# Token tile 0 of nine down units in groups of four 32-row matmuls

## The chip, the cores and the metric

The kernel runs on one core of one Trainium2 chip. The metric is device time in microseconds (us) of one launch, the median of the runs. An engine works through its own list of instructions in order; engines wait for each other by semaphores. The five lists are those of TensorE (PE; its weight loads, LDWEIGHTS, are listed as PEld), VectorE (DVE), ScalarE (ACT), GpSimd (POOL) and SyncE (SP, which here issues DMAs).

## What is computed

Two transformer blocks in float32 on 256 tokens of width 2048. The first mixes a gated linear attention with a gated convolution and ends in a feed-forward layer; the second has a dilated and a neighbourhood attention. The part that the change touches is the feed-forward layer's second product:

```python
h2 = rms_norm(x, g_ffn[l])
hid = jnp.square(jax.nn.relu(jnp.einsum('bsd,df->bsf', h2, w_ffn_up[l])))   # 2048 -> 8192
x = x + jnp.einsum('bsf,fd->bsd', hid, w_ffn_down[l])                       # 8192 -> 2048
```

## The kernel before

**Units and chunks.** All large products are cut into 80 units of one form: 256 tokens by 2048 contraction rows by 512 output columns. A unit is four chunks, numbered s = 0 to 319 through the program; a chunk is 512 contraction rows, that is four steps k of 128 rows. The list UNITS gives the order. In it the feed-forward layer is four quads, each of four units "up" and then four units "down"; the downs are numbered j = 0 to 15, j // 4 says which 2048 of the 8192 contraction rows a unit takes and j % 4 which 512 of the 2048 output columns.

**A product in three.** To keep float32 accuracy with fp32r operands, each operand is split into a high and a low part. A weight chunk arrives by DMA in raw (three buffers, SP's list, L513); ACT writes its high part to whi (L674), DVE its low part to wlo (L954). The activations lie transposed in SBUF in a set, setA for the downs, with contraction rows on the 128 partitions. For each step k and each tile t of 128 tokens `products` issues three matmuls of 128 rows, 128 token columns and 512 output columns: low by high (L1390), high by low (L1391), high by high (L1392). All add up in one PSUM bank, acc[u % 2][t]: two banks a unit, in two sets that take turns. A chunk is 24 matmuls, a unit 96.

**Banks.** PSUM has eight banks here: four acc and four side. The side banks go round robin over all other uses (transposes, attention scores and so on), in an order that `number` writes down once: the n-th use takes bank n % 4. Before use n, `take` makes PE wait until use n - 4 has been read, told by the semaphore s_read of that bank. During a down unit with j % 4 of 1, 2 or 3 nothing uses them: the last transposes of a quad (turn_up) are done in the first chunk of the unit with j % 4 = 0.

**After a unit.** The last matmul of each chunk counts s_mm up. When a down unit's last chunk is done, DVE's `post` adds its two banks, one after the other, to the running sum X1 in SBUF (L1097). DVE's list around that reads: the split of chunk s + 2, `post`, the split of chunk s + 3. ACT may overwrite whi for chunk s when s_mm shows that chunk s - 3 is done; SP loads raw again when DVE has split it.

**Attention scores.** In the second block `scores` (L1450, L1454) is the one place where matmuls of 64 rows stand side by side: head h on partitions 0 to 63 and head h + 1 on 64 to 127, each into a side bank of its own, 256 columns each. `values` (L1478) has matmuls of 128 rows by 256 columns. `zeros` (L1405) is a run of matmuls on a cleared buffer at the start of the program.

Of the kernel before, what the change touches and what calls it, by code (L numbers as in the profile page):

```python
# [135 lines left out]
    return []  # L136


def tmp_use(job, a):
    if job == "post" and UNITS[a][0] in ("q", "k", "r", "cc", "cb", "yb", "up", "q2", "k2", "y"):  # L140
        return [a]
    if job in ("turn_wo", "turn_x2"):
        return [a]
    return []


SN = {}
# [17 lines left out]
def number():  # L165
    order = []
    tmps = []
    for s in range(NS):
        for job, a in jobs(s):
            order += side_uses(job, a)  # L170
            tmps += tmp_use(job, a)
    for n, key in enumerate(order):
        SN[key] = n
    for n, u in enumerate(tmps):
        TN[u] = n
    return tmps
# [5 lines left out]
def two_block_program(nc, T, C, out):  # L182
# [8 lines left out]
    with ctx:  # L191
# [166 lines left out]
        def full(*key):  # L358
            n = SN[key]
            return s_full[n % 4], n // 4 + 1  # L360

        def seen(*key):
            n = SN[key]
            return s_read[n % 4], n // 4 + 1
# [4 lines left out]
        def evacuated(u):  # L369
            return s_ev[u % 2], 2 * (u // 2) + 2  # L370

        def split_done(s):
            return 4 * s + 4 if s < 4 else 13 + s
# [571 lines left out]
        def vector(e):  # L945
# [99 lines left out]
            def post(u):  # L1045
                nonlocal dv
                kind, j = UNITS[u]
                a0, a1 = acc[u % 2]
                ev = s_ev[u % 2]
                cols = slice(512 * j, 512 * j + 512)  # L1050
                if u < len(UNITS) - 1:
                    e.wait_ge(*mm_done(u))
                if kind in ("q", "k", "cc", "q2", "k2"):
                    rs = rstd[2] if kind in ("q2", "k2") else rstd[0]
                    e.wait_ge(s_rstd, 3 if kind in ("q2", "k2") else 1)
                    e.wait_ge(*tmp_free(u))
                    e.tensor_scalar(tmp_of(u)[:, 1, :], a1[:, :], rs[:, 1:2], None, ALU.mult).then_inc(ev, 1)
                elif kind == "v":
                    e.tensor_scalar(V[:, 1, cols], a1[:, :], rstd[0][:, 1:2], None, ALU.mult).then_inc(ev, 1)
                elif kind == "r":  # L1060
                    e.wait_ge(*evacuated(u))
                    e.wait_ge(s_ro, 1)
                    for t in range(2):
                        tm = tmp_of(u)[:, t, :]
                        e.scalar_tensor_tensor(out=tm, in0=V[:, t, cols], scalar=ro[:, t, j:j + 1], in1=tm, op0=ALU.mult,
                                               op1=ALU.mult).then_inc(s_rx, 1)
                elif kind == "ya":
                    e.wait_ge(*evacuated(UI["ga", j]))
                    for t in range(2):
                        g = GA[:, t, cols]  # L1070
                        e.tensor_tensor(g, acc[u % 2][t][:, :], g, ALU.mult).then_inc(ev, 1)
                elif kind == "cx":
                    e.wait_ge(*evacuated(u - 1))
                    for t in range(2):
                        tm = tmp_of(u - 1)[:, t, :]
                        e.scalar_tensor_tensor(out=tm, in0=acc[u % 2][t][:, :], scalar=rstd[0][:, t:t + 1], in1=tm,
                                               op0=ALU.mult, op1=ALU.mult).then_inc(ev, 1)
                elif kind == "cb":
                    e.wait_ge(*tmp_free(u))
                    e.wait_ge(s_cu, j + 1)  # L1080
                    for t in range(2):
                        e.scalar_tensor_tensor(out=tmp_of(u)[:, t, :], in0=acc[u % 2][t][:, :], scalar=rstd[0][:, t:t + 1],
                                               in1=tmp_of(u - 2)[:, t, :], op0=ALU.mult, op1=ALU.mult).then_inc(ev, 1)
                elif kind == "yb":
                    e.wait_ge(*evacuated(UI["gb", j]))
                    e.wait_ge(*tmp_free(u))
                    for t in range(2):
                        e.tensor_tensor(tmp_of(u)[:, t, :], acc[u % 2][t][:, :], GB[:, t, cols], ALU.mult).then_inc(ev, 1)
                    tm = tmp_of(u)[:, :, :]
                    e.wait_ge(*evacuated(u))  # L1090
                    e.tensor_tensor(tm, tm, GA[:, :, cols], ALU.add).then_inc(s_yb, 1)
                elif kind in ("wo", "down"):
                    if kind == "wo":
                        e.wait_ge(s_x1, 16)
                    for t in range(2):
                        xv = X1[:, t, 512 * (j % 4):512 * (j % 4) + 512]
                        e.tensor_tensor(xv, acc[u % 2][t][:, :], xv, ALU.add).then_inc(ev, 1)  # L1097
                elif kind == "up":
                    e.wait_ge(s_rstd, 2)
                    e.wait_ge(*tmp_free(u))  # L1100
                    e.tensor_scalar(tmp_of(u)[:, 1, :], a1[:, :], rstd[1][:, 1:2], 0.0, ALU.mult, ALU.max).then_inc(ev, 1)  # L1101
                elif kind == "v2":
                    for t in range(2):
                        e.wait_ge(s_vh, 2 * j + t + 1)
                        e.scalar_tensor_tensor(out=vs[j][t][:, :, 64:128],
                                               in0=acc[u % 2][t][:, :].rearrange("p (h d) -> p h d", h=8),
                                               scalar=rstd[2][:, t:t + 1], in1=asf(vs[j][t][:, :, 0:64]), op0=ALU.mult,
                                               op1=ALU.subtract).then_inc(ev, 1)
                elif kind == "out":
                    e.wait_ge(s_x2[j], 16)  # L1110
                    for t in range(2):
                        xv = X2[:, t, cols]
                        if j == 3:
                            e.wait_ge(s_mm, NS - 2 + t)
                        e.scalar_tensor_tensor(out=xv, in0=xv, scalar=ALPHA, in1=acc[u % 2][t][:, :], op0=ALU.mult,
                                               op1=ALU.add).then_inc(ev, 1)
                        e.wait_ge(ev, 2 * (u // 2) + t + 1)
                        e.bn_stats(bst[:, t, j, :], xv).then_inc(s_dv, 1)
                        dv += 1
                        if j == 3:  # L1120
                            e.wait_ge(s_dv, dv)
                            e.bn_aggr(mv[:, t, :], bst[:, t, :, :].rearrange("p a b -> p (a b)")).then_inc(s_dv, 1)
                            dv += 1
                            finish(t)
# [242 lines left out]
        def tensor(e):  # L1367
            def take(key):
# [2 lines left out]
                    e.wait_ge(s_read[n % 4], n // 4)  # L1371
                return side[n % 4], s_full[n % 4]

            def products(s, tiles=(0, 1), ks=range(4)):
                u, c, r = s // 4, s % 4, s % 3
                hi, lo = hi_lo_of(u)
                if c == 0 and ks[0] == 0 and u >= 2:
                    e.wait_ge(*evacuated(u - 2))
                for k in ks:
                    kk = 4 * c + k  # L1380
                    if (kk % 2 == 0 or u == 0) and ready(u, kk):
                        e.wait_ge(*ready(u, kk))
                    if s < 4:
                        e.wait_ge(s_lo, 4 * s + k + 1)
                    elif k == ks[0]:
                        e.wait_ge(s_lo, split_done(s))
                    for t in tiles:
                        o = acc[u % 2][t][:, :]
                        xh, xl = hi[:, kk, 128 * t:128 * t + 128], lo[:, kk, 128 * t:128 * t + 128]
                        e.matmul(o, xl, whi[r][:, k, :], start=kk == 0, stop=False)  # L1390
                        e.matmul(o, xh, wlo[r][:, k, :], start=False, stop=False)  # L1391
                        f = e.matmul(o, xh, whi[r][:, k, :], start=False, stop=kk == 15)  # L1392
                if k == 3 and (s < NS - 3 or s == NS - 1):
                    f.then_inc(s_mm, 1)
# [88 lines left out]
            zeros(11)  # L1483
            e.wait_ge(s_id, 16)
            for s in range(NS):
                if s < NS - 3:
                    products(s)
                elif s == NS - 1:
                    for t in range(2):
                        for c in range(NS - 3, NS):  # L1490
                            products(c, (t,))
# [126 lines left out]
```

## Time and profile before

| | |
|---|---|
| median of 3 runs | 2230.9 us (2230.81 to 2230.92) |
| span of the profiled execution | 2229.0 us; its time outside the span isn't listed, the median is 1.9 us longer |
| PE | busy 2217.9 us (100%), 10314 matmuls |
| DVE | busy 1274.6 us (57%) |
| ACT | busy 991.3 us (44%) |
| POOL | busy 225.7 us (10%) |
| mean granted TensorE clock | 0.999 of 2.4 GHz |
| DMA | 444.89 MB, 200 GB/s on average |

The span runs from the first to the last instruction that the profiler recorded. A matmul's busy time overlaps that of the next, so that the distance between starts, and not the duration, is what a matmul costs in a row of them. Idle time of an engine that the others don't wait for costs nothing.

### The profile page before, as it was taken

How to read it: one execution, taken by the hardware profiler on the slowest of the kernel's cores; microseconds unless marked ns; L12 is line 12 of the kernel's file. 1: busy time of each engine (PE TensorE's matmuls, PEld its weight loads, DVE VectorE, ACT ScalarE, POOL GpSimd, SP SyncE). 2: the span in 40 equal slices, each digit the busy share in tenths (PEclk: the TensorE clock that was granted, in tenths of full speed). 3: DMA queues.
4: the chain of work that ended last, by engine and by line, in shares of the span. 5: the costliest groups of instructions: out<-in, count | busy, mean ns of one | idle time of the engine just before them, and what ended most of it. 6: DMA issues, size and time to landing. Idle time of an engine off the chain costs nothing.

```text
span 2229.0 us, 24387 instructions
## 1 busy us (share of the span) xinstructions
PE 2217.9 (100%) x10314; PEld 1844.9 (83%) x10314; DVE 1274.6 (57%) x1061; ACT 991.3 (44%) x950; POOL 225.7 (10%) x253
## 2 busy tenths in 40 slices
PE   9999999999999999999999999999999999999998
PEld 8888888888888888888888888888888888888886
DVE  6577645545556545555454444554555577786755
ACT  7464654333333443344433433433444455555642
POOL 1023010000000000000000100000100121353201
PEclk9999999999999999999999999999999999999999
DMA  9554556678877766655565555555555756555663
GB/s 321 185 179 162 169 180 199 208 221 224 243 228 231 217 202 199 226 186 191 177 201 188 189 189 189 188 189 189 188 185 194 250 191 196 182 177 176 220 238 117
DMA packets 217100, 444.89 MB, mean 200 GB/s; under 512 B 9316, under 2 KB 10484, under 8 KB 216096
## 3 DMA queue, kind: packets, MB, share of 16 engines
q1 hardware_dynamic: 206976, 411.07, 56.1%
q0 software_dynamic: 9728, 32.18, 6.1%
q8 instruction: 81, 1.33, 0.2%
q14 instruction: 27, 0.22, 0.0%
q10 hardware_dynamic: 288, 0.10, 0.0%
HBM read 427.08 MB, written 12.06 MB: 197 GB/s over the span
## 4 chain that ended last, share of the span: by engine, by line
PE 100%; DVE 0%; POOL 0%; POOLq 0%; ACT 0%; issue 0%
PE acc L1390 31%; PE acc L1391 31%; PE acc L1392 31%; PE side L1400 2%; PE side L1478 1%; PE side L1414 1%; PE side L1450 1%; PE side L1464 1%; PE acc L1405 0%; PE side L1435 0%; PE side L1433 0%; PE side L1434 0%; PE side L1499 0%; PE side L1500 0%; POOL X L657 0%; PE side L1521 0%
## 5 line engine op out<-in xcount | busy, mean ns | idle before, releaser
L954 DVE TENSOR_TENSOR wlo<-raw,whi 128x2048 fp32r<-128x2048 f32 x380 | 892.1, 2348 | 739.3 <-ACT whi L674 739.2
L674 ACT ACTIVATE whi<-raw 128x2048 fp32r<-128x2048 f32 x380 | 727.7, 1915 | 784.9 <-PE acc L1392 762.2
L1390 PE MATMUL acc<-whi,setA_lo 128*128 128x512 f32 x1792 | 700.6, 391 | 0.0
L1392 PE MATMUL acc<-whi,setA_hi 128*128 128x512 f32 x1792 | 697.4, 389 | 0.0
L1391 PE MATMUL acc<-wlo,setA_hi 128*128 128x512 f32 x1792 | 697.4, 389 | 0.0
L1390 PE MATMUL acc<-whi,setB_lo 128*128 128x512 f32 x1280 | 502.9, 393 | 0.0
L1391 PE MATMUL acc<-wlo,setB_hi 128*128 128x512 f32 x1280 | 498.8, 390 | 0.0
L1392 PE MATMUL acc<-whi,setB_hi 128*128 128x512 f32 x1280 | 498.3, 389 | 0.0
L1392 PEld LDWEIGHTS acc<-whi,setA_hi 128*128 128x128 f32 x1792 | 336.4, 188 | 70.1
L1390 PEld LDWEIGHTS acc<-whi,setA_lo 128*128 128x128 f32 x1792 | 336.5, 188 | 69.9 <-DVE setA_lo L985 0.6
L1391 PEld LDWEIGHTS acc<-wlo,setA_hi 128*128 128x128 f32 x1792 | 336.6, 188 | 68.2
L1390 PEld LDWEIGHTS acc<-whi,setB_lo 128*128 128x128 f32 x1280 | 240.4, 188 | 50.6
L1392 PEld LDWEIGHTS acc<-whi,setB_hi 128*128 128x128 f32 x1280 | 240.3, 188 | 50.6
L1391 PEld LDWEIGHTS acc<-wlo,setB_hi 128*128 128x128 f32 x1280 | 240.5, 188 | 48.0
L625 POOL TENSOR_TENSOR tmp<-tmp 128x1024 f32<-128x1024 f32 x16 | 30.3, 1896 | 753.5 <-DVE tmp L1101 753.5
L568 POOL TENSOR_TENSOR bia<-bia,msk 128x512 f32<-128x512 f32 x32 | 50.1, 1567 | 80.3 <-DMA bia<-t_scratch 40.8
L919 ACT ACTIVATE Sm<-Sm,nmx 128x256 f32<-128x256 f32 x64 | 32.1, 502 | 51.7 <-DVE nmx L1361 51.7
L679 ACT ACTIVATE setA_hi<-side 128x512 fp32r<-128x512 f32 x40 | 21.8, 596 | 70.9 <-PE side L1400 70.9
L605 POOL TENSOR_TENSOR DD<-cum 128x2048 f32<-128x2048 f32 x8 | 36.4, 4553 | 146.2 <-DVE cum L1238 91.8
L1400 PE MATMUL side<-ident,tmp 128*128 128x128 f32 x352 | 45.6, 272 | 0.0
L961 DVE TENSOR_TENSOR setA_lo<-side,setA_hi 128x512 fp32r<-128x512 f32 x40 | 25.8, 686 | 34.4 <-ACT setA_hi L679 34.4
L565 POOL DMA_DIRECT2D bia<-rb_scratch x64 | 39.1, 617 | 58.6 <-DVE Sm L1354 57.1
(205 smaller groups left out, 1000.8 us busy)
## 6 DMA issues: line engine op xcount, KB each, us to landing
raw<-in_w_in SPq DMA_DIRECT2D x188, 1024.0 KB, 5.2
raw<-in_w_ffn_up SPq DMA_DIRECT2D x64, 1024.0 KB, 5.3
raw<-in_w_ffn_down SPq DMA_DIRECT2D x64, 1024.0 KB, 5.1
raw<-in_w_gla_out SPq DMA_DIRECT2D x16, 1024.0 KB, 5.2
raw<-in_w_conv_out SPq DMA_DIRECT2D x16, 1024.0 KB, 5.2
raw<-in_w_o SPq DMA_DIRECT2D x16, 1024.0 KB, 5.2
raw<-in_w_out SPq DMA_DIRECT2D x16, 1024.0 KB, 5.2
t_scratch<-t5v POOLq DMA_DIRECT2D x8, 512.0 KB, 7.3
```

The lines of the kernel that those rows point to most:

```text
L565: e.dma_start(dst, src).then_inc(s_bia[b], 16)
L568: e.tensor_tensor(bia[b][:, :, :], bia[b][:, :, :], msk[h // 16][:, :, :], ALU.add).then_inc(s_mb, 1)
L605: e.tensor_tensor(dv, cv, ref, ALU.subtract).then_inc(s_xd, 1)
L625: e.tensor_tensor(tm, tm, tm, ALU.mult).then_inc(s_pq, 1)
L674: e.activation(whi[r][:, :, :], raw[r][:, :, :], ACT.Copy).then_inc(s_hi, 1)
L919: e.activation(Sm[b][:, t, :], Sm[b][:, t, :], ACT.Exp, bias=nmx[b][:, t:t + 1], accum_out=den[b][:, t:t + 1]).then_inc(s_ex, 1)
L954: e.tensor_tensor(wlo[r][:, :, :], raw[r][:, :, :], asf(whi[r][:, :, :]), ALU.subtract).then_inc(s_lo, 1)
L961: e.tensor_tensor(lo[:, 2 * b:2 * b + 2, :], two(side[n % 4][:, :]), asf(hi[:, 2 * b:2 * b + 2, :]), ALU.subtract).then_inc(s_read[n % 4], 1)
L1390: e.matmul(o, xl, whi[r][:, k, :], start=kk == 0, stop=False)
L1391: e.matmul(o, xh, wlo[r][:, k, :], start=False, stop=False)
L1392: f = e.matmul(o, xh, whi[r][:, k, :], start=False, stop=kk == 15)
L1400: f = e.transpose(bank[:, 256 * j + 128 * t:256 * j + 128 * t + 128], src(t, 2 * b + j), ident[:, :])
```

## The change

In the nine down units with j < 12 and j % 4 of 1, 2 or 3, the products of tile 0 are cut along the contraction: each matmul of 128 rows becomes four of 32 rows, on partitions 0 to 31, 32 to 63, 64 to 95 and 96 to 127. The first goes to acc[u % 2][0] as before, the other three to three side banks ("rows", u, 1 to 3), which are numbered among the other uses at the unit's first chunk. In each chunk the 48 matmuls of 32 rows come first, then the 12 of tile 1, which stay as they were. After the unit DVE adds the three side banks to X1 as well.

```diff
+def in_quarters(u):
+    kind, j = UNITS[u]
+    return kind == "down" and j < 12 and j % 4 > 0
...
+        if s % 4 == 0 and in_quarters(s // 4):
+            order += [("rows", s // 4, i) for i in range(1, 4)]
...
                         e.tensor_tensor(xv, acc[u % 2][t][:, :], xv, ALU.add).then_inc(ev, 1)
+                    if in_quarters(u):
+                        e.wait_ge(*evacuated(u))
+                        xv = X1[:, 0, 512 * (j % 4):512 * (j % 4) + 512]
+                        for i in range(1, 4):
+                            n = SN["rows", u, i]
+                            e.wait_ge(*full("rows", u, i))
+                            if i > 1:
+                                e.wait_ge(*seen("rows", u, i - 1))
+                            e.tensor_tensor(xv, side[n % 4][:, :], xv, ALU.add).then_inc(s_read[n % 4], 1)
...
+            def products_in_quarters(s):
+                u, c, r = s // 4, s % 4, s % 3
+                hi, lo = hi_lo_of(u)
+                banks = [acc[u % 2][0]]
+                if c == 0:
+                    e.wait_ge(*evacuated(u - 2))
+                    for i in range(1, 4):
+                        take(("rows", u, i))
+                for i in range(1, 4):
+                    banks.append(side[SN["rows", u, i] % 4])
+                e.wait_ge(s_lo, split_done(s))
+                for k in range(4):
+                    kk = 4 * c + k
+                    if kk % 2 == 0 and ready(u, kk):
+                        e.wait_ge(*ready(u, kk))
+                    for m, (x, w) in enumerate(((lo, whi), (hi, wlo), (hi, whi))):
+                        first, last = kk == 0 and m == 0, kk == 15 and m == 2
+                        for i, bank in enumerate(banks):
+                            rows = slice(32 * i, 32 * i + 32)
+                            f = e.matmul(bank[:, :], x[rows, kk, 0:128], w[r][rows, k, :], start=first, stop=last)
+                            if last and i > 0:
+                                f.then_inc(s_full[SN["rows", u, i] % 4], 1)
+                for k in range(4):
+                    kk = 4 * c + k
+                    o = acc[u % 2][1][:, :]
+                    xh, xl = hi[:, kk, 128:256], lo[:, kk, 128:256]
+                    e.matmul(o, xl, whi[r][:, k, :], start=kk == 0, stop=False)
+                    e.matmul(o, xh, wlo[r][:, k, :], start=False, stop=False)
+                    f = e.matmul(o, xh, whi[r][:, k, :], start=False, stop=kk == 15)
+                f.then_inc(s_mm, 1)
...
-                if s < NS - 3:
+                if in_quarters(s // 4):
+                    products_in_quarters(s)
+                elif s < NS - 3:
                     products(s)
```

PE's list at the border between the units j = 1 and j = 2, before (acc10 and acc11 are the banks of the unit that ends, acc00 and acc01 of the one that begins; in brackets what an instruction waits for):

```order
L1391 MATMUL acc11<-wlo1_56,setA_hi_58 128x512
L1392 MATMUL acc11<-whi1_53,setA_hi_58 128x512
L1390 MATMUL acc00<-whi2_54,setA_lo_59 128x512 [waits s_lo,s_ev0]
L1391 MATMUL acc00<-wlo2_57,setA_hi_58 128x512
L1392 MATMUL acc00<-whi2_54,setA_hi_58 128x512
L1390 MATMUL acc01<-whi2_54,setA_lo_59 128x512
```

The same place in the changed kernel:

```order
L1418 MATMUL acc11<-wlo1_56,setA_hi_58 128x512
L1419 MATMUL acc11<-whi1_53,setA_hi_58 128x512
L1410 MATMUL acc00<-whi2_54,setA_lo_59 128x512 [waits s_read1,s_read0,s_lo,s_read3,s_ev0]
L1410 MATMUL side3<-whi2_54,setA_lo_59 128x512
L1410 MATMUL side0<-whi2_54,setA_lo_59 128x512
L1410 MATMUL side1<-whi2_54,setA_lo_59 128x512
L1410 MATMUL acc00<-wlo2_57,setA_hi_58 128x512
L1410 MATMUL side3<-wlo2_57,setA_hi_58 128x512
```

One matmul has become four (the shape that is printed is that of the output), and the first of the unit now waits for three side banks.

DVE's list at the end of the unit j = 1, before:

```order
L954 TENSOR_TENSOR wlo0_55<-raw0_49,whi0_52 128x2048 [waits s_hi]
L1097 TENSOR_TENSOR X1_68<-acc10,X1_68 128x512 [waits s_mm]
L1097 TENSOR_TENSOR X1_68<-acc11,X1_68 128x512
L954 TENSOR_TENSOR wlo1_56<-raw1_50,whi1_53 128x2048 [waits s_hi]
```

In the changed kernel, with side0 to side2 the unit's three side banks:

```order
L1105 TENSOR_TENSOR X1_68<-acc10,X1_68 128x512 [waits s_mm]
L1105 TENSOR_TENSOR X1_68<-acc11,X1_68 128x512
L1114 TENSOR_TENSOR X1_68<-side0,X1_68 128x512 [waits s_full0,s_ev1]
L1114 TENSOR_TENSOR X1_68<-side1,X1_68 128x512 [waits s_read0,s_full1]
L1114 TENSOR_TENSOR X1_68<-side2,X1_68 128x512 [waits s_read1,s_full2]
L962 TENSOR_TENSOR wlo1_56<-raw1_50,whi1_53 128x2048 [waits s_hi]
```

Three additions have come in between the two of `post` and the next split, each waiting for the one before.

## Rows read from the trace of the kernel before

**Rows 1.** The page's chain that ended last: share of the span by engine.

```profile
PE 100%; DVE 0%; POOL 0%; POOLq 0%; ACT 0%; issue 0%
```

**Rows 2.** Timeline of DVE (start, duration, engine, line, operation), around a down unit.

```profile
1123.25 1.29 DVE L1097 TENSOR_TENSOR X<-acc,X 128x512 f32<-128x512 f32 x2 [1.14 <-PE acc L1392]
...
1141.58 2.29 DVE L954 TENSOR_TENSOR wlo<-raw,whi 128x2048 fp32r<-128x2048 f32 x1 [3.15 <-ACT whi L674]
1145.01 1.29 DVE L1097 TENSOR_TENSOR X<-acc,X 128x512 f32<-128x512 f32 x2 [1.14 <-PE acc L1392]
1147.34 2.29 DVE L954 TENSOR_TENSOR wlo<-raw,whi 128x2048 fp32r<-128x2048 f32 x1 [1.04 <-ACT whi L674]
```

**Rows 3.** Timeline of PE around the first attention scores: products, pairs, products.

```profile
1797.14 0.39 PE L1392 MATMUL acc<-whi,setB_hi 128*128 128x512 f32 x1
1797.46 0.38 PE L1450 MATMUL side<-kTa,qTl 64*128 64x256 f32 x1
1797.46 0.38 PE L1454 MATMUL side<-kTa,qTl 64*128 64x256 f32 x1
1797.68 0.28 PE L1450 MATMUL side<-kTl,qTa 64*128 64x256 f32 x1
1797.69 0.28 PE L1454 MATMUL side<-kTl,qTa 64*128 64x256 f32 x1
...
1798.15 0.27 PE L1450 MATMUL side<-kTa,qTa 64*128 64x256 f32 x1
1798.16 0.27 PE L1454 MATMUL side<-kTa,qTa 64*128 64x256 f32 x1
1798.36 0.50 PE L1390 MATMUL acc<-whi,setB_lo 128*128 128x512 f32 x1
1798.70 0.40 PE L1391 MATMUL acc<-wlo,setB_hi 128*128 128x512 f32 x1
1798.94 0.40 PE L1392 MATMUL acc<-whi,setB_hi 128*128 128x512 f32 x1
...
1800.80 0.39 PE L1391 MATMUL acc<-wlo,setB_hi 128*128 128x512 f32 x1
```

**Rows 4.** Timeline of the weight loads at the same place.

```profile
1797.46 0.18 PEld L1450 LDWEIGHTS side<-kTa,qTl 64*128 64x128 f32 x1 [0.35 <-issue]
1797.46 0.18 PEld L1454 LDWEIGHTS side<-kTa,qTl 64*128 64x128 f32 x1
1797.57 0.19 PEld L1450 LDWEIGHTS side<-kTl,qTa 64*128 64x128 f32 x1
```

**Rows 5.** Timeline of PE, 128-row matmuls of 256 columns in a row.

```profile
2095.92 0.28 PE L1478 MATMUL side<-PT,vs 128*128 128x256 f32 x1
...
2096.64 0.28 PE L1478 MATMUL side<-PT,vs 128*128 128x256 f32 x1
```

**Rows 6.** Timeline of PE, the last matmul of a down unit.

```profile
1122.82 0.39 PE L1392 MATMUL acc<-whi,setA_hi 128*128 128x512 f32 x1
```

**Rows 7.** Timeline of DVE, additions that wait for the ones before.

```profile
874.07 1.29 DVE L1088 TENSOR_TENSOR tmp<-acc,GB 128x512 f32<-128x512 f32 x2 [1.14 <-PE acc L1392]
875.39 1.22 DVE L1091 TENSOR_TENSOR tmp<-tmp,GA 128x1024 f32<-128x1024 f32 x1
```

**Rows 8.** Groups by line, DVE, 942 to 1725 us: count, busy, mean ns of one.

```profile
L1097 DVE TENSOR_TENSOR X<-acc,X 128x512 f32<-128x512 f32 x40 | 25.8, 686 | 22.8 <-PE acc L1392 22.8
```

**Rows 9.** Timeline of the program's start: DVE, PE.

```profile
0.93 0.48 DVE L948 MEMSET tmp<- 128x512 f32 x1 [0.93 <-PEq L1597]
1.47 4.67 PE L1405 MATMUL acc<-tmp 128*128 128x128 f32 x22 [1.47 <-DVE tmp L948]
...
6.37 0.40 PE L1391 MATMUL acc<-wlo,setA_hi 128*128 128x512 f32 x1
6.61 0.40 PE L1392 MATMUL acc<-whi,setA_hi 128*128 128x512 f32 x1
```

**Rows 10.** Windows of the end, PE: length, busy (count), granted clock, DMA.

```profile
2215.00:2220.00 5.00, 4.32 (x20) 1.00 0.57 210
2220.00:2225.00 5.00, 0.00 (x0) 0.93 0.14 52
```

## The prediction

> **What bounds the kernel now.** I read the chain of work that ended last first: all of it is PE [rows 1]. The kernel is as long as PE's list, and whatever lengthens that list, or leaves PE waiting, lengthens the kernel by as much; DVE and ACT count only where PE waits for them. Next I read what a product matmul costs in a row of them. DVE starts on two neighbouring down units at 1123.25 and 1145.01 [rows 2]; 96 matmuls lie between, so one costs 21.76 / 96 = 0.2267 us. A 128-row matmul of 256 columns costs (2096.64 - 2095.92) / 6 = 0.120 us [rows 5]. The 256 columns between the two are worth 0.107 us, 512 columns therefore 0.213 us, and some 0.013 us of each matmul is not streaming. The third view is the one place where matmuls of fewer rows stand side by side, the attention scores [rows 3]. The last is how DVE works through additions that wait for each other [rows 2, 7, 8].
>
> **The groups of four.** Nine units of 48 tile-0 matmuls are 432 groups. Each takes the place of one matmul of 0.2267 us, and must stream the same 512 columns. Four abreast are not in the trace; two are. In the scores the second of a pair starts within 0.01 us of the first, and the pairs follow at (1798.15 - 1797.68) / 4 = 0.1175 us [rows 3], against 0.120 for one full matmul of that width [rows 5]: two strips cost no more than one whole. So a group costs at best the bare streaming, 0.213 (-0.013 a group, -5.7 us in all), and at worst, if each of the two strips that the pairs don't show adds the full 0.01 of rounding, about 0.017 more than now (+7.5 us). I take 0, since the pair is nearest and lies 0.0025 under the whole matmul. A gain much beyond 5.7 is excluded: the columns have to be streamed.
>
> The Trainium skill ("TensorE: Matmul & The Clock Gate", Part 3) gives 3.07 times for four row tiles of 32 rows, not 4: by that a group would cost 4 x 0.2267 / 3.07 = 0.295 us, an estimate, and the change another 30 us. The same part's span rule, about 4 ns for each further tile, would add 5 us. Our pairs, at 2 x 0.120 / 0.1175 = 2.04 times, speak for the second and against the first.
>
> **Going in and out of the strips.** Each of the 36 chunks now changes from 128-row matmuls to strips and back. Rows 3 show both changes. In: the first pair starts 0.32 after the last full matmul instead of 0.227 (+0.09), and the second pair 0.22 after the first instead of 0.1175 (+0.10): its weight load begins only at 1797.57, 0.11 after the first pair's [rows 4], so that a load stands bare. Out: 0.21 from the last pair to the full matmul instead of 0.1175 (+0.09), 0.34 to the next one instead of 0.227 (+0.11), then slightly long distances. The whole passage, from 1797.14 to the eleventh product after it at 1800.80, took 3.66 us; without any change it would be 0.227 + 6 x 0.1175 + 10 x 0.2267 = 3.20. One passage costs **0.46 us**. In the changed kernel twelve full matmuls follow each strip part, enough for the tail to be paid in full. 36 x 0.46 = **16.6 us**, all on PE's list. If the tail of about 0.06 did not come, it would be 2.2 less. That these costs belong to the waits of the scores, not to the strips, I think unlikely: the pause before the second pair, and the one after the first full matmul, have no wait in front of them.
>
> **The banks.** A unit takes three of four side banks, the next takes the fourth and two of those three. Where a changed unit follows a changed one (j % 4 of 2 and 3, six times), PE's first matmul waits until DVE has read the former unit's first two side banks. DVE can't begin before that unit is over. Counted from the start of the unit's last matmul, 1122.82 [rows 6], DVE's first addition starts 0.43 later and the two that were there take 1.29 [rows 2]. A dependent addition follows 0.03 after its forerunner's end (874.07 + 1.29 to 875.39) [rows 7] and takes 0.69 [rows 8]; the chain needs two: 2 x 0.72 = 1.44. From DVE's end to PE's first load it is 0.05 to 0.06 (0.93 + 0.48 to 1.47) [rows 9]. PE starts 0.43 + 1.29 + 1.44 + 0.05 = 3.21 us after the last matmul. The ordinary change into strips would start it at 0.32, which is in the term above; the rest, 2.89, is new. Six times: **17.3 us**. The other three units follow j % 4 = 0, whose side banks were read long before. Nothing is behind this wait on PE but the products themselves, and all of them wait.
>
> **What is hidden.** DVE gets 27 more additions. Behind the third is queued the split of a chunk that PE needs two chunks later. Without the change DVE is done with the two additions at 1146.30 and idles 1.04 us before that split starts at 1147.34 [rows 2]; it would now start about 1.1 us later, while PE takes two chunks of 24 x 0.2267 = 5.4 us to come to it. The raw buffer goes back to SP that much later, also with a chunk of slack. I cost all this at nothing; if the cover were gone, it would be at most 9 x 1.1 = 10 us. ACT's and POOL's lists don't change. The wait for the split that stood before each chunk stands there still.
>
> **The sum.** 0 + 16.6 + 17.3 = 33.9 us on the profiled execution's span of 2229.0, so 2262.9; the median stands 1.9 above that span, which gives **2264.8 us**, 1.5% slower.
>
> **Rivals.** *The clock falls in the bank wait.* At the end of the program PE is idle from about 2219.3 on, and the granted clock averages 0.93 in the window from 2220 to 2225 [rows 10]: with 0.5 as the lower level (1.2 GHz) it fell some 5 us after the last matmul. A wait of 3 us was not long enough there, which speaks against this; but six waits are six chances. At the start the products run at the upper level by 6.37, 4.9 us after the first matmul [rows 9]. A fall would cost up to half of that, 2.4 us, each time: 2264.8 + 14.7 = 2279.5. The skill's same page, Part 1, has idleness halve the clock, which would make this the case to expect; the trace agrees only for the longer pause at the end.
>
> *The four overlap only in part.* If each strip kept the 0.013 us that isn't streaming, a group would cost 0.213 + 4 x 0.013 = 0.267, and the time would be 2264.8 + 432 x 0.040 = 2282. If the four weight loads went one after the other at 0.11 each [rows 4], 0.44 a group: 2264.8 + 432 x 0.21 = 2356. Against both speak the pairs, whose two loads start together and are hidden.
>
> *The four don't stand side by side at all*, so that the change doesn't do what it says: three more matmuls of 0.2267 in each group, +294, 2559 us.
>
> *Faster than before.* That takes one thing: strips that cost less than whole matmuls. To pay for 33.9 us a group would have to fall by 0.078 to under 0.148 us, below the 0.213 that 512 columns need. It would mean that streaming gets quicker with fewer rows, for instance to half, 0.107: 2264.8 - 432 x 0.12 = 2213. The pairs of half the rows show nothing of it.
>
> *One of the two waits is not there*: the passage without its bare loads and tail, at 0.18 instead of 0.46, would give 2255.
>
> **How the numbers follow.** The forecast with its bounds, 2257 to 2273: 0.70. The clock falls: 0.08. Overlap in part, up to 2285: 0.05; serial loads or matmuls, above 2300: 0.08. One wait missing, 2247 to 2256: 0.05. No change: 0.02; faster: 0.02. For 8 in 10 the range goes from 2256 to 2281. About 0.2% (4.5 us) is what can be told from no change here; slower than 2235.4 are all cases but the last two: 0.96, same 0.02, faster 0.02.
>
> **What would show it.** In the new trace, right: the starts of a group's first strip every 0.22 to 0.24 us; six pauses of PE of about 3 us, released by DVE's addition of a side bank; a first full matmul in each changed chunk of 0.50 us with 0.34 to the next; a changed unit of 96 former matmuls 21.8 + 4 x 0.46 = 23.6 us long, 26.5 with the wait. Wrong: a group of 0.27 or more, a granted clock below 1 behind a pause, or PE waiting for wlo or raw.

## The result and the profile after

The changed kernel takes 2278.1 us (median of 4 runs, 2271.3 to 2278.2) against 2230.9: 1.0204 times as long, 95% interval 1.0192 to 1.0216. The time lies inside the range given for 8 in 10, 2256 to 2281, but 13.3 us above the likeliest value and outside the forecast's own bounds, 2257 to 2273. The direction came out, and so did the terms of the groups and of the passages; the bank waits were 1.7 us short, and a falling clock, which adds 11.3 us here, had been left out of the sum and given 8 in 100.

The page of the changed kernel, with the chain by engine that answers to [rows 1]:

```profile
span 2276.2 us, 27042 instructions
PE 2246.4 (99%) x11610; PEld 1853.8 (81%) x11610; DVE 1294.4 (57%) x1088; ACT 991.2 (44%) x950; POOL 226.0 (10%) x253
PE 99%; DVE 1%; issue 0%; POOL 0%; POOLq 0%; ACT 0%; DVEq 0%
```

PE is still the bound, but now the chain holds 1% of DVE: there PE waits. The span has grown by 47.2 us. The next fence is PE's timeline in the first changed chunk of all (start, duration, engine, line, operation); L1410 are the strips, the matmuls of 32 rows, and L1417 to L1419 tile 1:

```profile
1122.86 0.39 PE L1440 MATMUL acc<-whi,setA_hi 128*128 128x512 f32 x1
1123.18 0.49 PE L1410 MATMUL acc<-whi,setA_lo 32*128 32x512 f32 x1
1123.18 0.50 PE L1410 MATMUL side<-whi,setA_lo 32*128 32x512 f32 x3
1123.52 0.39 PE L1410 MATMUL acc<-wlo,setA_hi 32*128 32x512 f32 x1
...
1125.14 0.39 PE L1410 MATMUL acc<-whi,setA_hi 32*128 32x512 f32 x1
1125.37 0.39 PE L1410 MATMUL acc<-whi,setA_lo 32*128 32x512 f32 x1
1125.60 0.38 PE L1410 MATMUL acc<-wlo,setA_hi 32*128 32x512 f32 x1
1125.83 0.38 PE L1410 MATMUL acc<-whi,setA_hi 32*128 32x512 f32 x1
1126.14 0.50 PE L1417 MATMUL acc<-whi,setA_lo 128*128 128x512 f32 x1
1126.48 0.39 PE L1418 MATMUL acc<-wlo,setA_hi 128*128 128x512 f32 x1
...
1129.09 0.49 PE L1410 MATMUL acc<-whi,setA_lo 32*128 32x512 f32 x1
```

Four strips start together, and settled groups follow at (1125.83 - 1125.14) / 3 = 0.23 us, the price of one whole matmul. The passages look as in [rows 3]: 0.32 in, 0.34 to the second group, 0.31 out, 0.34 to the second whole matmul. From strips to strips the chunk takes 1129.09 - 1123.18 = 5.91 us in place of 24 x 0.2267 = 5.44: **0.47 for a passage**, that is for going from whole matmuls into strips and back.

The end of that unit and the beginning of the next, on PE and then on DVE:

```profile
1146.49 0.39 PE L1419 MATMUL acc<-whi,setA_hi 128*128 128x512 f32 x1
1149.98 0.46 PE L1410 MATMUL acc<-whi,setA_lo 32*128 32x512 f32 x1 [3.10 <-DVE X L1114]
1150.52 0.57 PE L1410 MATMUL acc<-whi,setA_hi 32*128 32x512 f32 x1
1150.88 0.63 PE L1410 MATMUL acc<-whi,setA_lo 32*128 32x512 f32 x1
1151.31 0.63 PE L1410 MATMUL acc<-wlo,setA_hi 32*128 32x512 f32 x1
...
1157.47 0.49 PE L1410 MATMUL acc<-whi,setA_lo 32*128 32x512 f32 x1
```

```profile
1143.02 2.29 DVE L962 TENSOR_TENSOR wlo<-raw,whi 128x2048 fp32r<-128x2048 f32 x1 [3.62 <-ACT whi L682]
1146.91 1.29 DVE L1105 TENSOR_TENSOR X<-acc,X 128x512 f32<-128x512 f32 x2 [1.60 <-PE acc L1419]
1148.24 2.28 DVE L1114 TENSOR_TENSOR X<-side,X 128x512 f32<-128x512 f32 x3
1150.44 2.28 DVE L962 TENSOR_TENSOR wlo<-raw,whi 128x2048 fp32r<-128x2048 f32 x1
```

PE stands idle until DVE's additions of side banks release it, 3.49 us from start to start, six times in the program, 3.49 to 3.50 each. Over the ordinary entry of 0.32 that is **3.17**. Then groups follow not at 0.23 but at 1151.31 - 1150.88 = 0.43, and the chunk takes 1157.47 - 1149.98 = 7.49 in place of 5.91. The windows of PE (length, busy, granted clock, DMA) show why:

```profile
1140.89:1146.80 5.91, 5.91 (x61) 1.00 0.49 177
1150.57:1153.98 3.41, 3.41 (x40) 0.50 0.10 11
1153.98:1157.40 3.42, 3.42 (x24) 1.00 0.80 300
1177.88:1181.29 3.41, 2.93 (x28) 0.50 0.06 22
1341.72:1348.54 6.82, 6.03 (x50) 0.50 0.33 106
1372.44:1375.85 3.41, 3.41 (x40) 0.50 0.00 0
1536.28:1539.69 3.41, 3.24 (x32) 0.50 0.00 0
1563.58:1570.40 6.82, 5.66 (x49) 0.50 0.37 123
```

After or in each of the six pauses the clock is at its lower level, 1.2 GHz, for 3.4 or 6.8 us. Behind the first pause it falls when PE has already been working again for 0.6 us (1149.98 to 1150.57), in the sixth while PE still waits (1563.58, with the strips at 1564.74). The six chunks behind a pause are 1.58, 1.34, 2.73, 1.58, 1.49 and 2.56 us longer than 5.91: **11.3 us**. The account:

| | forecast | profile after |
|---|---|---|
| 432 groups against whole matmuls | 0 | 0 |
| 36 passages | 36 x 0.46 = 16.6 | 36 x 0.467 = 16.8 |
| six bank waits | 6 x 2.89 = 17.3 | 6 x 3.17 = 19.0 |
| lower clock | 0 (a rival: 14.7) | 11.3 |
| sum | 33.9 | 47.1, of the span's 47.2 |

### The profile page after: what moved, and what is told of

The parts are those of the page before. It is cut to its first block, busy times and chain, and to the rows that moved or that the text cites. A ratio compares the mean times of both kernels' runs of the same rounds, so it can differ in the third digit from the quotient of the medians.

```text
span 2276.2 us, 27042 instructions
## 1 busy us (share of the span) xinstructions
PE 2246.4 (99%) x11610; PEld 1853.8 (81%) x11610; DVE 1294.4 (57%) x1088; ACT 991.2 (44%) x950; POOL 226.0 (10%) x253
## 4 chain that ended last, share of the span: by engine, by line
PE 99%; DVE 1%; issue 0%; POOL 0%; POOLq 0%; ACT 0%; DVEq 0%
PE acc L1438 28%; PE acc L1439 28%; PE acc L1440 28%; PE acc L1410 3%; PE side L1410 2%; PE side L1448 2%; PE acc L1417 2%; PE acc L1419 1%; PE acc L1418 1%; PE side L1526 1%; PE side L1462 1%; PE side L1498 1%; PE side L1512 1%; DVE X L1114 0%; PE acc L1453 0%
## 5 line engine op out<-in xcount | busy, mean ns | idle before, releaser
L1439 PE MATMUL acc<-wlo,setA_hi 128*128 128x512 f32 x1504 | 585.7, 389 | 0.0
L1440 PE MATMUL acc<-whi,setA_hi 128*128 128x512 f32 x1504 | 585.6, 389 | 0.0
L1440 PEld LDWEIGHTS acc<-whi,setA_hi 128*128 128x128 f32 x1504 | 282.5, 188 | 59.0
L1439 PEld LDWEIGHTS acc<-wlo,setA_hi 128*128 128x128 f32 x1504 | 282.7, 188 | 57.2
L1410 PE MATMUL acc<-whi,setA_lo 32*128 32x512 f32 x144 | 64.4, 447 | 18.6 <-DVE X L1114 18.6
L1410 PE MATMUL side<-whi,setA_lo 32*128 32x512 f32 x432 | 65.5, 445 | 0.0
L1410 PE MATMUL side<-whi,setA_hi 32*128 32x512 f32 x432 | 61.6, 416 | 0.0
L1410 PE MATMUL side<-wlo,setA_hi 32*128 32x512 f32 x432 | 61.4, 415 | 0.0
L1417 PE MATMUL acc<-whi,setA_lo 128*128 128x512 f32 x144 | 60.4, 419 | 0.0
L1410 PE MATMUL acc<-whi,setA_hi 32*128 32x512 f32 x144 | 60.1, 417 | 0.0
L1410 PE MATMUL acc<-wlo,setA_hi 32*128 32x512 f32 x144 | 59.6, 414 | 0.0
```

The lines of the kernel that those rows point to most:

```text
L1410: f = e.matmul(bank[:, :], x[rows, kk, 0:128], w[r][rows, k, :], start=first, stop=last)
```

## The experiments

My theory after the result: three costs that can be told apart, the passages, the bank waits, and a clock that falls because PE stands idle in the bank waits. The rivals: the strips themselves let the clock fall, since only a quarter of the rows take part in a matmul; the cost of a passage goes with the number or height of the strips. Ratios and differences below are taken against the kernel before as it ran beside each, 2230.7 to 2231.1 us.

**Work in the pause (e1).** Where a changed unit follows a changed one, ahead of the wait for the side banks:

```diff
+                    if in_quarters(u - 1):
+                        e.wait_ge(s_lo, split_done(s))
+                        for i in range(12):
+                            e.matmul(banks[0][:, :], hi[:, 0, 0:128], whi[r][:, 0, :], start=True, stop=True)
```

> The changed kernel, with 12 further whole matmuls of 512 columns that PE issues ahead of each of the six bank waits (into the unit's own first bank, overwritten by the first real group; their products are thrown away). They last 12 x 0.227 = 2.7 us, so PE is idle for some 0.8 us instead of 3.1, and the strips still begin 3.49 us after the last real matmul, since DVE frees the bank no sooner. Theory (the clock falls because PE stands idle in the bank wait): no stretch below clock 1.0, six waits of 3.17 us over the ordinary passage and 36 passages of 0.467 us, 2230.9 + 19.0 + 16.8 = 2266.7 us. Rival (the strips of 32 rows, not the idle time, let the clock fall): falls as in the changed kernel, 2278 us.

Measured: 2266.74 us (2266.5 to 2267.0), ratio 1.016 (1.0145 to 1.0175). PE's timeline at the first of the six places, and its window from 900 to 1700 us:

```profile
1146.20 0.39 PE L1423 MATMUL acc<-whi,setA_hi 128*128 128x512 f32 x1
1146.43 2.88 PE L1400 MATMUL acc<-whi,setA_hi 128*128 128x512 f32 x12
1149.69 0.46 PE L1414 MATMUL acc<-whi,setA_lo 32*128 32x512 f32 x1 [0.38 <-DVE X L1114]
```

```profile
900.00:1700.00 800.00, 797.70 (x4834) 1.00 0.56 183
```

The strips begin as late as before, 1149.69 - 1146.20 = 3.49, but PE was idle for 0.38 us and the clock is 1.00. PE does 72 matmuls more, and the kernel is 11.4 us faster than the changed one: the lower clock of the changed kernel cost that much, and it came with the idle time, not with the strips, which are all still there.

**Side banks added early (e2).** The additions of the side banks move ahead of DVE's wait for the unit's last matmul; the strips of the last chunk are done 12 matmuls before it:

```diff
+                if in_quarters(u):
...
+                        e.tensor_tensor(xv, side[n % 4][:, :], xv, ALU.add).then_inc(s_read[n % 4], 1)
+                    e.wait_ge(*seen("rows", u, 3))
                 if u < len(UNITS) - 1:
                     e.wait_ge(*mm_done(u))
...
-                    if in_quarters(u):
-                        e.wait_ge(*evacuated(u))
...
-                            e.tensor_tensor(xv, side[n % 4][:, :], xv, ALU.add).then_inc(s_read[n % 4], 1)
```

> The changed kernel, but DVE adds the three side banks as soon as the strips of the unit's last chunk are done, while PE still multiplies tile 1, and the two acc banks after that. Theory: the bank the next unit waits for is read about when it begins, a wait of 0 to 0.4 us in place of 3.17; the clock stays; only the 36 passages of 0.467 us are left: 2230.9 + 16.8 + about 1.5 = 2249 us. Rival (strips let the clock fall): about 11 us more, 2260 us. Rival (part of the 3.17 us is the strips starting after another unit, not the banks): above 2252 us at clock 1.0.

Measured: 2248.56 us, ratio 1.0079 (1.0062 to 1.0096). The first of the six places, and PE's window:

```profile
1145.99 0.39 PE L1419 MATMUL acc<-whi,setA_hi 128*128 128x512 f32 x1
1146.46 0.46 PE L1410 MATMUL acc<-whi,setA_lo 32*128 32x512 f32 x1
```

```profile
900.00:1700.00 800.00, 799.48 (x4842) 1.00 0.57 187
```

The six pauses are 0.47 to 0.48 us from start to start, 0.16 over an ordinary entry, and the clock is 1.00. 2230.9 + 16.8 + 6 x 0.16 = 2248.7: with the wait both the pause and the fall are gone, and the passages are what is left. Both rivals, 2260 and above 2252, are out.

**Banks without strips (e3).** Whole matmuls, each of a chunk's steps k to a bank of its own:

```diff
-                        first, last = kk == 0 and m == 0, kk == 15 and m == 2
-                        for i, bank in enumerate(banks):
-                            rows = slice(32 * i, 32 * i + 32)
-                            f = e.matmul(bank[:, :], x[rows, kk, 0:128], w[r][rows, k, :], start=first, stop=last)
-                            if last and i > 0:
-                                f.then_inc(s_full[SN["rows", u, i] % 4], 1)
+                        first, last = c == 0 and m == 0, c == 3 and m == 2
+                        f = e.matmul(banks[k][:, :], x[:, kk, 0:128], w[r][:, k, :], start=first, stop=last)
+                        if last and k > 0:
+                            f.then_inc(s_full[SN["rows", u, k] % 4], 1)
```

> The changed kernel without strips: tile 0 has whole matmuls of 128 rows again, and each of a chunk's four steps goes to a bank of its own, so that the four banks, the wait for them and DVE's additions stay. Theory: no passages; the six waits last 3.49 - 0.23 = 3.26 us more than no wait, 19.6 us, and the clock falls as in the changed kernel, worth 6 to 12 us: 2256 to 2262 us. Rival (strips let the clock fall): clock 1.0 throughout, 2250.5 us.

Measured: 2260.43 us, ratio 1.0131 (1.0116 to 1.0146). PE's timeline at the first pause, the window in which the clock fell there, and a window over the second pause:

```profile
1144.61 0.39 PE L1417 MATMUL acc<-whi,setA_hi 128*128 128x512 f32 x1
1148.10 0.76 PE L1408 MATMUL acc<-whi,setA_lo 128*128 128x512 f32 x1 [3.10 <-DVE X L1114]
1148.66 0.63 PE L1408 MATMUL acc<-wlo,setA_hi 128*128 128x512 f32 x1
```

```profile
1147.00:1153.82 6.82, 5.72 (x14) 0.50 0.46 147
1172.44:1182.00 9.56, 6.46 (x29) 1.00 0.58 176
```

The same pause and the same lower clock, with not a strip in the down units: the rival that puts the fall down to the strips is out. Not each pause brought it: the second is as long as the others, 3.49 from start to start, and the clock stays at 1.00. Of the 29.5 us, 19.6 are the waits. The six chunks behind the pauses are 2.81, 0.12, 1.48, 1.70, 1.63 and 1.73 us longer than 5.44, 9.5 in all; 0.12 is the one without a fall.

**Two strips of 64 rows (e4).** One side bank a unit:

```diff
-            order += [("rows", s // 4, i) for i in range(1, 4)]
+            order += [("rows", s // 4, 1)]
...
-                            rows = slice(32 * i, 32 * i + 32)
+                            rows = slice(64 * i, 64 * i + 64)
```

> The changed kernel with two strips of 64 rows in place of four of 32: one side bank a unit, so that a unit's side bank was read long before it is used again and nothing waits for banks. Theory (a passage costs the same however high the strips are): 36 x 0.467 = 16.8, 2247.7 us, clock 1.0, a passage as long as in the changed kernel. Rival (the cost goes with the number of strips): half of that, 2239 us.

Measured: 2248.50 us, ratio 1.0078 (1.0063 to 1.0093), no pause, clock 1.00. The first chunk from strips to strips:

```profile
1123.29 0.49 PE L1410 MATMUL acc<-whi,setA_lo 64*128 64x512 f32 x1
...
1129.22 0.49 PE L1410 MATMUL acc<-whi,setA_lo 64*128 64x512 f32 x1
```

5.93 us, as with four strips within 0.02; 36 times these 0.02 are 0.7 of the 0.8 us above the forecast. The rival's 2239 is out: halving the number of strips and doubling their height leaves the cost where it was. What they share is the change between whole matmuls and strips. Why that costs what it does, no run takes apart.

**Fewer passages (e5, e9).** On top of e2, tile 1 ahead of the strips in a unit's first and third chunk:

```diff
+                if c % 2 == 0:
+                    tile_one()
+                    f = strips()
+                else:
+                    strips()
+                    f = tile_one()
```

> As e2_side_early, but in the first and third chunk of a unit tile 1 comes ahead of the strips, so that the strips of two chunks lie together: 18 passages in place of 36, and 12 whole matmuls between the end of a unit and the next strips. Theory: 2230.9 + 18 x 0.467 = 2239.3 us, no wait, clock 1.0. Rival (the cost goes with the number of strip matmuls, 1728 as before): 2248 us as e2_side_early.

Measured: 2243.09 us, ratio 1.0055 (1.004 to 1.007): under the rival's 2248, but 3.8 us more than forecast. Its trace points to a reason: the wait for the side banks still stood ahead of tile 1. The last product of a unit and the next unit's first:

```profile
1145.79 0.39 PE L1425 MATMUL acc<-whi,setA_hi 128*128 128x512 f32 x1
1146.54 0.47 PE L1423 MATMUL acc<-whi,setA_lo 128*128 128x512 f32 x1 [0.35 <-DVE X L1066]
```

0.75 in place of 0.23, six times, is 3.1 us. With the wait just ahead of the strips (e9):

```diff
-                    for i in range(1, 4):
-                        take(("rows", u, i))
...
                     tile_one()
+                    if c == 0:
+                        for i in range(1, 4):
+                            take(("rows", u, i))
                     f = strips()
```

> As e5_half_passages, whose trace shows tile 1 of each second and third unit starting 0.74 us after the last product in place of 0.23, since the wait for the side banks stands ahead of it; here that wait stands behind tile 1, just ahead of the strips. Theory: the six pauses go, 18 passages of 0.467 us are left: 2230.8 + 8.4 = 2239.2 us. Rival (the time over 8.4 us in e5_half_passages is the strips of two chunks standing together): 2242 to 2243 us.

Measured: 2239.17 us, ratio 1.0036 (1.0023 to 1.005), no pause left, so that was the reason. 8.1 us for 18 passages: 0.45 each.

**More passages (e6).** On top of e2, strips and tile 1 in one loop over k:

```diff
-                for k in range(4):
-                    kk = 4 * c + k
                     o = acc[u % 2][1][:, :]
```

> As e2_side_early, but strips and tile 1 change places at every step k: 12 strip matmuls, 3 whole ones, and so on, 144 passages in place of 36. Theory: a passage costs what its starts show, 0.092 in, 0.108 before the second group, 0.105 out, 0.108 before the second whole matmul, with a shorter tail of 0.01 to 0.03: about 0.43, 2230.9 + 144 x 0.43 = 2293 us, clock 1.0. Rival (the cost goes with the number of strip matmuls): 2248 us.

Measured: 2299.07 us, ratio 1.0307 (1.029 to 1.0324). The starts of two steps, one behind the other, in PE's timeline:

```profile
1124.80 0.49 PE L1410 MATMUL acc<-whi,setA_lo 32*128 32x512 f32 x1
...
1126.59 0.49 PE L1410 MATMUL acc<-whi,setA_lo 32*128 32x512 f32 x1
```

1.79 us for six matmuls' worth, 6 x 0.2267 = 1.36: 0.43 a passage, as forecast, 62 us in all. The other 6 were not forecast: the last strips now end only three matmuls before the unit does, DVE's early additions come too late, and the six pauses are back at 1.28 to 1.44 us from start to start. The clock is 1.00 over them.

**Side banks first (e8).** DVE starts after the unit as in the changed kernel, but adds the side banks ahead of the two acc banks:

```diff
-                    for t in range(2):
-                        xv = X1[:, t, 512 * (j % 4):512 * (j % 4) + 512]
-                        e.tensor_tensor(xv, acc[u % 2][t][:, :], xv, ALU.add).then_inc(ev, 1)
                     if in_quarters(u):
-                        e.wait_ge(*evacuated(u))
...
                             e.tensor_tensor(xv, side[n % 4][:, :], xv, ALU.add).then_inc(s_read[n % 4], 1)
+                        e.wait_ge(*seen("rows", u, 3))
+                    for t in range(2):
+                        xv = X1[:, t, 512 * (j % 4):512 * (j % 4) + 512]
+                        e.tensor_tensor(xv, acc[u % 2][t][:, :], xv, ALU.add).then_inc(ev, 1)
```

> The changed kernel, but after the unit's end DVE adds the side banks ahead of the two acc banks, so that the banks the next unit waits for are free after two additions and not after four. Theory: strips start 0.43 + 2 x 0.69 + 0.10 + 0.23 = 2.14 us after the last product in place of 3.49, six waits of 1.82 us over the ordinary passage, 10.9 us; idle PE time of about 1.75 us each. If the clock holds over that: 2230.9 + 16.8 + 10.9 = 2258.6 us. Rival (any pause of microseconds lets the clock fall): 2265 to 2270 us.

Measured: 2264.07 us (2261.8 to 2265.4), ratio 1.0148 (1.0133 to 1.0163). The pause, 2.17 us from start to start, is 0.03 longer than forecast; the third of them, and a window later:

```profile
1333.20 0.39 PE L1419 MATMUL acc<-whi,setA_hi 128*128 128x512 f32 x1
1335.37 0.46 PE L1410 MATMUL acc<-whi,setA_lo 32*128 32x512 f32 x1 [1.78 <-DVE X L1110]
```

```profile
1336.43:1339.84 3.41, 3.41 (x36) 0.50 0.03 13
```

1.78 us of idleness were enough here. In the profiled run the clock fell behind three of the six pauses; the chunks behind these three are 1.56, 1.52 and 1.56 us longer than 5.91, and 2258.6 + 4.6 = 2263.2 is that run's time (2263.22). So neither the theory, which had the clock hold, nor the rival, which had it fall each time, came out. Over the four runs, 3.6 us apart, the fastest has the highest mean granted clock, 0.997 against 0.995 to 0.996.

**The changed kernel again (e10),** with no edit.

> The changed kernel once more, unedited: its first four runs gave 2278.1 to 2278.2 and once 2271.28. Theory (how many of the six bank waits let the clock fall, and for how long, differs from run to run, all else is the same): every run lies between 2266.7 (no fall) and 2279, in steps that go with the mean granted clock. Rival (the clock falls each time alike): all runs within 1 us of 2278.

Measured: 2275.5, 2278.3, 2278.0, 2272.9, 2278.1 us at mean granted clocks of 0.994, 0.992, 0.993, 0.995, 0.993. All lie above e1's 2266.7, two of them not within 1 us of 2278, and the time goes with the clock; the kernel before stays within 0.9 us over nine runs beside it. In the profile, taken at 2275.5 us, the sixth pause passes without a fall:

```profile
1561.31 0.39 PE L1419 MATMUL acc<-whi,setA_hi 128*128 128x512 f32 x1
1564.80 0.46 PE L1410 MATMUL acc<-whi,setA_lo 32*128 32x512 f32 x1 [3.10 <-DVE X L1114]
```

```profile
1561.31:1572.00 10.69, 7.59 (x84) 1.00 0.61 193
```

It is as long as the other five, which all have one. The span is 2273.7 us, 2.5 less than in the profile above, and the fall at this place cost 2.56 there: the theory of this run holds.

## Why the prediction was right, and where it was not

*Over all.* The time fell inside the range because the range reached to 2281, past the falling clock's 2279.5. The sum, 33.9 us, holds for the three terms that it has, 35.8 measured; what it lacks is the clock.

*The groups.* Right: four abreast cost what one costs. In e9, where 24 groups stand in a row, the later ones follow at 0.227 us, as whole matmuls do. By the 3.07 times that the Trainium skill gives ("TensorE: Matmul & The Clock Gate", Part 3) the prediction had estimated 0.295 for a group; the trace doesn't bear that out here.

*The passages.* Right, 0.467 against 0.46, and shown by e5, e6 and e9 to go with their number, by e4 to be the same for 64 rows. The pattern had been read at one place, the first attention scores [rows 3].

*The bank waits.* The mechanism was right and is shown by e2; the term was short by 0.28 us a wait. The step that was mis-sized is the one on delays: it took 0.03 from one addition to the next and 0.05 from DVE to PE, from rows in which one semaphore is waited for [rows 7, 9]. Here DVE's additions of side banks wait for two each. The first starts 0.04 after the one before (1146.91 + 1.29 to 1148.24), about as forecast; but the three take 2.28 us, 3 x 0.69 and two gaps of 0.10. The second one then ends at 1148.24 + 2 x 0.69 + 0.10 = 1149.72, and PE's first load, with five semaphores to wait for ahead of it, starts at 1149.95, 0.23 later:

```profile
1149.95 0.18 PEld L1410 LDWEIGHTS acc<-whi,setA_lo 32*128 32x128 f32 x1 [3.50 <-issue]
```

Its matmul starts 0.03 behind the load, at 1149.98: 0.07 + 0.18 + 0.03 is the 0.28. What fills the gaps can be seen in the trace, where such an instruction has others ahead of it that do nothing but wait. PE's sequencer runs two of them after the second addition (1149.76 to 1149.82, 1149.88 to 1149.93); DVE's runs one between the first and the second (1148.97 to 1148.99), while the one for the first addition was over at 1146.95.

*The clock.* Here the mechanism was wrong, and the step that failed is the inference from [rows 10], "a wait of 3 us was not long enough there", which put the clock at nothing. That row shows when the clock fell after the last matmul of the program, once; it doesn't show that shorter pauses are safe. After or in pauses with 3.10 us of idle PE the clock fell in 16 of 18 cases (six of six in the first profile of the changed kernel, five of six each in those of e10 and e3), after 1.78 us in three of six (e8), after at most 1.05 us in none (e1, e2, e5, e6). By the prediction's own list, a granted clock below 1 behind a pause was a sign of being wrong. The Trainium skill ("TensorE: Matmul & The Clock Gate", Part 1), which has idleness halve the clock, pointed the right way: the windows show 0.50. The rival, 2279.5, was 1.4 us off, in part by luck: it priced the falls at 14.7 where they cost 11.3, and the waits and passages under it were 1.9 short. The price of a fall, up to 2.4, was read from the program's start; 1.3 to 2.8 were measured. What decides whether a given pause of 1.8 or 3.1 us costs a fall, and how long it lasts, isn't settled by these runs.

*What is hidden.* Right: DVE's later split is waited for by nobody; no pause of PE beside the six.

## What to carry to other kernels

Cutting a full-height matmul into strips side by side gained nothing here, since a group of four takes as long as the one matmul, 0.227 us, and each passage into strips and back cost 0.43 to 0.47 us, so strips belong together. A wait that puts a pause of two or three microseconds into a saturated TensorE should be priced twice, as the pause and as the slower stretch that came with 19 of the 24 pauses of 1.78 or 3.10 us profiled here. Filling the pause with throwaway matmuls gave back the second part (e1, 11.4 us), taking it away gave back both (e2, 29.5 us). When buffers rotate, look at who reads them last, and when: what e2 changes is only the moment at which DVE adds the side banks.

## What the runs showed of the hardware that I had not expected

The granted clock can fall after TensorE has gone back to work: 0.6 us behind the end of a 3.1 us pause in the changed kernel, 1.06 us behind the end of a 1.78 us pause in e8 (1335.37 to 1336.43). And a pause of the same length can pass without a fall, as in e10 and e3. An instruction that waits for several semaphores started later than one that waits for one, 0.23 against 0.05 us on TensorE and 0.10 against 0.03 on VectorE. In the changed kernel's trace the further waits are instructions of their own on the sequencer, 0.05 us each on TensorE and 0.02 on VectorE. They cost where they come after the last semaphore: the first addition of a side bank, whose extra wait was over 1.3 us earlier, has a gap of 0.04 only.
